# Second layer of a two-layer trunk step: three pieces of VectorE and ScalarE work given another place in their queues

**Trace summary.** The page is one execution under the profiler, slowest core; times in us unless marked ns, Lnnn a source line. Parts: engine busy times, 40 slices in busy tenths (PEclk is TensorE's granted clock), DMA queues, the critical chain, the costliest instruction groups (busy, mean ns, idle before and its releaser), DMA issues.

```text
span 1439.0 us, 19757 instructions
## 1 busy us (share of the span) xinstructions
PE 1279.8 (89%) x7731; PEld 1124.8 (78%) x7731; DVE 899.7 (63%) x1155; ACT 772.7 (54%) x1115; POOL 283.3 (20%) x236
## 2 busy tenths in 40 slices
PE   4797898899999998895984898899999999999995
PEld 1695566799889986893663688889889889898894
DVE  0537766543433344565655643789799799799776
ACT  2557664452323325314545423577777777777773
POOL 0357860200010012000003011003203213123113
PEclk9997798899999998997995797899999999999998
DMA  9741794243444344311950102399899899899882
GB/s 320 205 145 59 253 331 152 88 147 91 142 133 132 96 151 149 118 59 38 308 177 0 31 22 102 118 340 321 284 336 326 277 341 320 284 346 308 292 289 89
DMA packets 178361, 277.68 MB, mean 193 GB/s; under 512 B 7120, under 2 KB 105192, under 8 KB 178264
## 3 DMA queue, kind: packets, MB, share of 16 engines
q1 hardware_dynamic: 176040, 269.87, 56.8%
q0 software_dynamic: 2224, 6.49, 1.5%
HBM read 274.02 MB, written 2.31 MB: 192 GB/s over the span
## 4 chain that ended last, share of the span: by engine, by line
PE 72%; DVE 11%; issue 8%; ACT 4%; POOL 2%; DMA 2%; SPq 0%; DVEq 0%; ACTq 0%; POOLq 0%
PE psB L1888 5%; PE psB L1890 5%; PE psB L1889 5%; PE psB L1420 4%; PE psB L1422 4%; PE psB L1421 4%; PE psA L1888 3%; PE psA L1890 3%; PE psA L1889 3%; DVE Wl L2480 2%; PE psB L1501 2%; PE psB L1644 2%; PE psB L1645 2%; PE psB L1643 2%; PE psA L1420 2%
## 5 line engine op out<-in xcount | busy, mean ns | idle before, releaser
L2480 DVE TENSOR_TENSOR Wl<-raw,Wh 128x1408 fp32r<-128x1408 f32 (+2 forms) x144 | 246.9, 1738 | 57.2 <-ACT Wh L1320 56.4
L1951 DVE TENSOR_TENSOR Wl<-raw,Wh 128x2048 fp32r<-128x2048 f32 (+4 forms) x64 | 133.8, 2096 | 139.2 <-ACT Wh L1000 139.1
L1320 ACT CAST Wh<-raw 128x1408 fp32r<-128x1408 f32 (+2 forms) x144 | 197.0, 1376 | 27.1 <-PE psA L1890 14.3
L1000 ACT CAST Wh<-raw 128x2048 fp32r<-128x2048 f32 (+4 forms) x64 | 109.8, 1724 | 114.1 <-PE psB L1645 64.2
L1888 PE MATMUL psA<-Wh,hTh 128*128 128x352 f32 x360 | 118.2, 328 | 0.7 <-ACT hTl L1326 0.7
L1890 PE MATMUL psA<-Wh,hTl 128*128 128x352 f32 x360 | 116.4, 323 | 0.0
L1889 PE MATMUL psA<-Wl,hTh 128*128 128x352 f32 x360 | 115.9, 322 | 0.0
L905 POOL TENSOR_TENSOR yc<-yc,work 128x414 f32<-128x414 f32 x90 | 100.9, 1143 | 67.9 <-ACT work L1085 65.3
L1420 PE MATMUL psB<-Wh,hTh 128*128 128x256 f32 (+2 forms) x356 | 105.4, 296 | 6.6 <-DVE work L2059 3.8
L1421 PE MATMUL psB<-Wl,hTh 128*128 128x256 f32 (+2 forms) x356 | 104.6, 294 | 0.0
L1422 PE MATMUL psB<-Wh,hTl 128*128 128x256 f32 (+2 forms) x356 | 104.5, 294 | 0.0
(11 more groups left out here) (364 smaller groups left out, 3353.8 us busy)
## 6 DMA issues: line engine op xcount, KB each, us to landing
raw<-in_l_moe_w SPq DMA_DIRECT2D x108, 704.0 KB, 5.7
raw<-in_l_ada_w SPq DMA_DIRECT2D x48, 1024.0 KB, 5.8
raw<-in_l_ffn_w SPq DMA_DIRECT2D x28, 1024.0 KB, 5.2
raw<-in_l_moe_w SPq DMA_DIRECT2D x27, 768.0 KB, 6.4
gate_b<-in_l_moe_w SPq DMA_DIRECT2D x18, 768.0 KB, 7.0
gate_b<-in_l_moe_w SPq DMA_DIRECT2D x18, 704.0 KB, 5.7
raw_tail<-in_l_moe_w SPq DMA_DIRECT2D x18, 704.0 KB, 5.7
raw<-in_l_w_in SPq DMA_DIRECT2D x11, 1024.0 KB, 5.3
```

Of the source, the lines that this page charges most:

```text
L1000: act.copy(hi_of(u), raw_of(u)).then_inc(hi_ready, 1)
L1320: act.copy(half_of(Wh, h), raw_half(h)).then_inc(half_hi, 1)
L1951: dve.tensor_tensor(lo_of(u), raw_of(u), hi_of(u).bitcast(F32), ALU.subtract).then_inc(lo_ready, 1)
L2480: dve.tensor_tensor(half_of(Wl, h), raw_half(h), half_of(Wh, h).bitcast(F32), ALU.subtract).then_inc(half_lo, 1)
```

**Old kernel.**

- median of 3 runs: 1439.28 us (1437.03 to 1442.11)
- profiled execution, its own time: 1440.79 us
- its span: 1439.0 us
- PE busy: 1279.8 us (89%)
- DVE busy: 899.7 us (63%)
- ACT busy: 772.7 us (54%)
- POOL busy: 283.3 us (20%)
- chain that ended last: PE 72%, DVE 11%, issue 8%, ACT 4%

**Computes.**

```python
h = rms_norm(x, n1_g) * (1.0 + sc1) + sh1
z = h @ w_in                                   # (rows, 1952)
dq, dk, dv, qa, kva, kr = split(z, ...)        # qa: 256 columns, kva: 128, kr: 32
q  = rms_norm((rms_norm(qa, qa_g) @ w_qb).reshape(B, S, 8, 96), mq_g)
kv = (rms_norm(kva, kva_g) @ w_kvb).reshape(B, S, 8, 128)
k_nope, v = split(kv, [64])
k  = rms_norm(concatenate([k_nope, broadcast(kr)]), mk_g)
lam = exp(sum(lq1 * lk1)) - exp(sum(lq2 * lk2)) + LAMBDA_INIT
```

**Change tried.** Three places change; no operation is added or left out. On VectorE the four small operations that form the two sums for `lam` now stand ahead of the wait for the first layer's last addition, not behind it. In the input product's first unit (`j == 0`) VectorE copies the three banks out before it splits the unit that `step` asks for, not after. In the latent products ScalarE squares the first two query items after groups 7 and 11, with VectorE's sum of the first item after its copy of group 12, and ScalarE takes the root of those sums after group 13; before, all of this stood behind the wait for all 14 groups.

```diff
@@ ScalarE, latent products and prep2
                     act.copy(dst, psB[b % 3][:, 0:dst.shape[-1]]).then_inc(lat_out, 1)
+                if g in (7, 11):
+                    act.wait_ge(psB_free, first["lat"]["B"] + 2 * NT)
+                    squares(2, g // 11)
+                if g == 13:
+                    qk_root(QK, MLA_H)
             g0 = first["prep2"]["T"]
             act.wait_ge(psB_free, first["lat"]["B"] + 14)
-            squares(2, 0)
-            squares(2, 1)
-            qk_root(QK, MLA_H)
@@ VectorE, ahead of the second layer's first norm
-            dve.wait_ge(x_added, 18)
             for n, (q, k) in enumerate((("l1_lambda_q1", "l1_lambda_k1"), ("l1_lambda_q2", "l1_lambda_k2"))):
                 link(dve.tensor_tensor(scr[:, 0:HD], G[q], G[k], ALU.mult))
                 ins = dve.tensor_reduce(stats[:, 88 + n:89 + n], scr[:, 0:HD], AX.X, ALU.add)
                 if n == 0:
                     link(ins)
             ins.then_inc(lam_in, 1)
+            dve.wait_ge(x_added, 18)
             norm(1, 0)
@@ VectorE, input product
             for j in range(8):
                 u = base["in", 1] + j
-                if j < 7:
+                if 0 < j < 7:
                     step(u)
...
                     columns_out(u, first["in1"]["B"] + NT * j + t, dst)
+                if j == 0:
+                    step(u)
@@ VectorE, latent products
                     columns_out(base["lat", 1] + j, b0 + g, lat_columns(g))
+                if g == 12:
+                    request = sums_item(2, 0)
             dve.wait_ge(psB_free, b0 + 14)
-            request = sums_item(2, 0)
```

**Effect.** Change in run time: -0.32%.

| | before | after |
|---|---|---|
| median of 13 runs each | 1437.03 us | 1433.23 us |
| lowest to highest | 1435.91 to 1442.11 | 1428.97 to 1434.71 |
| ratio after / before | | 0.9968 (95% interval 0.9958 to 0.9977) |
| the profiled execution's own time, span | 1440.79, 1439.0 us | 1432.71, 1430.9 us |

By the ratio, the change makes the kernel faster by 0.32%, 4.6 us (3.3 to 6.0); the two medians lie 3.8 us apart. The median of 3 runs that stood ahead of the prediction, 1439.28 us, is 2.25 us above that of 13. The two profiled executions differ by more than the times, 8.1 us, because the first layer, which the change does not touch, ends earlier in the one after: VectorE's last gate product of that layer starts at 551.62 us and not at 555.60 us. In the profiled executions of all the kernels here, which share that layer, it starts anywhere from 550.45 to 555.60 us.

A forecast was written before the change was run, and what follows sets the result against it. At all three places TensorE was taken to stand still for VectorE and ScalarE. Gains of 0.9 + 4.7 + 1.6 = 7.2 us, or 4.6 with the lower clock, were taken as 6.5: 1432.8 us, range 1429.5 to 1437.0.

The forecast's parts named there:

- The first unit's columns: Input product: with the first unit's copies ahead of the split, the third unit starts 4.7 us earlier, near 588.2 us.
- The new wait: Input product, ahead of the third unit: TensorE idles 1.7 us for the second unit's first copy.
- The doubt whether it would lower the clock again: Input product, third unit: if 1.7 us of idling lowers the clock, about 2.6 of the 4.7 us are lost.
- The scalar sums: Behind the first layer: four operations of 0.23 us each fit into VectorE's idle time; the norm comes 0.9 us earlier.
- The query squares: Latent products: first query item's sum and root move beside the keys' products; the reciprocal comes 1.6 us earlier.
- The feared delay of ScalarE's copies of the keys: Latent products: earlier squares delay these copies; with a later clock fall, 1444 us; slower by over 0.3%: 0.05.
- that what follows should only move forward: Behind all three places: the work hangs on TensorE or the same chains and only moves forward; no size given.
- the 7.2 us of the sum: Whole kernel: gains of the three places, 0.9 + 4.7 + 1.6 = 7.2 us, without a lower clock.
- The 4.6 us that the prediction gave for a lower clock in the input product: Whole kernel: the summed gain if the new idle time lowers the clock, 4.6 us instead of 7.2.

**Why the prediction was right on the time and wrong on what followed.**

**The main cause.** The kernel is 4.6 us faster (3.3 to 6.0) because VectorE frees the banks of the input product's first unit before it splits a unit that nobody waits for yet. TensorE's wait of 3.82 us is gone, the second unit runs at the full clock and no longer half of it at 1.2 GHz, and the input product ends 4.4 us sooner. That part alone gave 0.9957 of the time before (0.9943 to 0.9970). With the old wait kept and filled with products whose result nobody reads, the clock alone was mended: the input product ended 2.4 us sooner and the time stayed at 1.0003 (0.9992 to 1.0014). So the shorter wait, 1.62 us for 3.82, is the likelier carrier of the gain; this split is argued, as no run changed the wait alone.

**The first unit's columns, 4.7 us forecast: right, 4.4 measured.** The chain was read as it came: TensorE goes on at once, then waits for the second unit's first copy, which VectorE can only bring forward by the time of the copies. The new wait was forecast at 1.7 us and is 1.62. The doubt whether it would lower the clock again is settled: behind it the clock is 1.00. The Trainium skill, page "TensorE: Matmul & The Clock Gate", section "What's actually happening", says that throttled is the default state and that activity releases the throttle; the traces agree, 0.50 behind the idle 3.82 us and 1.00 when 27 products were put into it. How much an idle time costs was not fixed, though: with only the scalar sums moved, the clock was 0.70 in the 5.7 us behind a wait of 3.83 us.

**The scalar sums, 0.9 us forecast: 0.7 measured.** The four operations were priced at 0.23 us each, from a moment when GpSimd had finished. Ahead of the wait they run beside its additions, and the two products, with two tensors to read, take 0.67 and 0.93 us, while the sum between them, which reads one, keeps 0.22 beside an addition. The Trainium skill, page "SBUF — State Buffer", section "SBUF: two separate sides", calls the ports that VectorE and GpSimd share an exclusive lock: a VectorE operation with two inputs in SBUF waits for a running GpSimd operation that reads SBUF. The trace agrees: the second product ends at 554.11 us, just behind GpSimd's last addition, at 554.03 us.

**The query squares, 1.6 us forecast: 1.69 measured in place, none that the time shows.** The first reciprocal follows the last latent copy after 1.32 us instead of 3.01. But the change without this part took 0.9968 of the time before, as the change with it, and this part alone took 1.0002 (0.9988 to 1.0016). By the traces, from the first layer's last gate product to the end, it is worth 0.4 us in the whole change (879.28 us with it, 879.64 without) and 0.8 us alone, each from single executions; the timing's intervals, near 2 us to either side, would not show even the full 1.7 us for sure. The feared delay of ScalarE's copies of the keys did not come: the last four start within 4.09 us, as before.

**The step that failed: that what follows should only move forward.** The three parts won 6.8 us between them, near the 7.2 us of the sum, and 2.7 us came back in the stages behind them: 0.5 us on the way to the first attention, 0.4 us from there to the end of the latent products (as much with the squares left in their old place), 1.0 us in the second attention, 0.8 us among the experts. In three of these the windows in which the time is lost show a lower granted clock than before (0.60 for 0.87, 0.66 for 0.83, 0.89 for 0.94); on the way to the first attention, eight transposes took 1.97 us and not 1.09. The two kernels with the early squares have the longer second attention (115.94 us both), the five without them, the kernel before and the change without this part among these, have 114.86 to 115.28 us. The prediction named a lower clock only as a risk inside the input product, where it did not come.

**The time.** 1432.8 us was forecast and 1433.23 measured, but the gain was forecast at 6.5 us and is 4.6 (3.3 to 6.0). That the two times agree so closely is luck: the kernel before was measured at 1439.28 us ahead of the prediction, and at 1437.03 us over more runs. The 4.6 us that the prediction gave for a lower clock in the input product match by luck too, as the clock stayed at 1.00 there and the loss came behind it.

**What stays open.** The traces show where the clock is lower after, and that in the second attention and among the experts it goes with the early squares; why the second attention's clock depends on the moment at which the normalising of queries and keys ahead of it (prep2) ends, and which product among the experts pays the 0.8 us, was not taken apart. The columns alone were timed at 6.2 us (4.3 to 8.2) where their profiled execution accounts for 3.0 us. Timed alone, the three parts add up to more than the whole change (6.2 us, none, and 1.7 us for the sums, 0.1 to 3.5, against 4.6); the intervals are wide enough to allow it. And single executions differ by 2 us and more in stretches that no part of the change explains, so the sums over a whole trace are weaker evidence than the stretches that repeat in several kernels.

**What to carry to other kernels.**

In an engine's queue, put copies that free a bank ahead of work whose reader is still a unit away: here moving one split behind three copies ended a wait of 3.82 us and the half clock behind it. A gain in front of stages in which the granted clock rises and falls is not safe there: read the granted clock of those stages before and after, stretch by stretch, since by the traces 1.7 us won ahead of an attention came back almost in full, where its clock and that of the experts were lower. And price a moved operation by what will run beside it in its new place (0.67 and 0.93 us here), not by its row in the old one (0.23 us).

**What the runs showed of the hardware.**

A lower clock can be moved rather than removed. With the idle time ahead of the second unit filled by 27 products nobody reads, that unit ran at 1.00 and the input product ended 2.4 us sooner, yet the kernel took 1.0003 of the time before (0.9992 to 1.0014): the clock was lower behind the input product, where 0.5 us came back (on the way to the first attention 0.71 with the wait filled and 0.59 to 0.60 with the columns moved, 0.87 before). What a wait costs in clock is not fixed: behind 3.8 us of idling, the next 5.7 us were granted 0.50 in the kernel before and 0.70 with only the scalar sums moved. A lower mean clock does not lengthen every stretch either: at 0.75 the way to the first attention took 16.95 us, at 0.87 16.93. Yet in ten microseconds of the second attention the clock was the same to the digits shown in both kernels with early squares (0.66) and in the five without (0.83): there it repeated between executions, and can be compared between traces.
